# Gate maps of the first half: the multiply from VectorE to GpSimd, with a copy out of PSUM on ScalarE

**Profiler page.** How to read it: one execution, slowest core, us unless ns; L and a number is a source line. 1 busy time by engine, 2 the same in 40 slices (tenths; PEclk the granted TensorE clock), 3 DMA queues, 4 the chain that set the end, 5 groups by cost and what they waited for, 6 DMA issues and landing times.

```text
span 3838.2 us, 50457 instructions
## 1 busy us (share of the span) xinstructions
PE 3503.9 (91%) x13798; PEld 2242.7 (58%) x13798; DVE 2625.1 (68%) x5586; ACT 990.7 (26%) x2151; POOL 1381.8 (36%) x1220
## 2 busy tenths in 40 slices
PE   6998998999868999989979889989997589999997
PEld 4555445777754458874445554457766544688643
DVE  5656016899898677877556641279898977777765
ACT  2333112323353003330023330123333620133100
POOL 0000002454333656666400000034444246656763
PEclk8998999999978999999989989999998899999998
DMA  6322215888757999999952222168877589999997
GB/s 248 137 99 76 98 62 188 316 308 326 270 171 244 405 395 396 362 369 386 355 211 104 98 82 104 51 254 331 309 273 265 181 297 396 404 382 372 389 388 314
DMA packets 274016, 999.73 MB, mean 260 GB/s; under 512 B 31353, under 2 KB 48249, under 8 KB 262785
## 3 DMA queue, kind: packets, MB, share of 16 engines
q0 software_dynamic: 153600, 553.72, 38.2%
q1 hardware_dynamic: 120194, 443.42, 30.8%
HBM read 971.85 MB, written 25.17 MB: 260 GB/s over the span
## 4 chain that ended last, share of the span: by engine, by line
PE 76%; DVE 12%; issue 3%; ACT 2%; DVEq 2%; DMA 2%; another core or an unknown queue 1%; ACTq 0%; POOL 0%; SPq 0%; POOLq 0%
PE ps L610 23%; PE ps L563 18%; PE ps L803 9%; PE ps L553 5%; PE ps L530 5%; PE ps L521 3%; PE ps L618 3%; DVE arena L1446 2%; PE ps L498 2%; DVE mod L1466 2%; DVE mod L1452 2%; PE ps L641 1%; PE ps L664 1%; PE ps L719 1%
## 5 line engine op out<-in xcount | busy, mean ns | idle before, releaser
L1186 POOL DMA_INDIRECT arena<-in_u_dram,idx x512 | 652.8, 1275 | 1011.1 <-issue 658.4
L563 PE MATMUL ps<-hT,mod 128*128 128x256 f32 x4096 | 929.8, 380 | 1.2 <-issue 1.1
L610 PE MATMUL ps<-arena 128*128 128x512 f32 x2048 | 879.8, 592 | 3.7 <-ACT hT L981 3.7
L1186 POOL DMA_INDIRECT arena<-in_v_dram,idx x512 | 631.7, 1234 | 617.0 <-DVE mod L1452 363.5
L563 PEld LDWEIGHTS ps<-hT,mod 128*128 128x128 f32 x4096 | 760.9, 191 | 95.6 <-issue 2.1
L1446 DVE CUSTOM_DVE_ANT_0 arena<-arena 128x1024 f32<-128x1024 f32 x512 | 617.8, 1224 | 232.0 <-DMA arena<-in_u_dram,idx 213.5
L1452 DVE SCALAR_TENSOR_TENSOR mod<-arena,mod 128x1024 f32<-128x1024 f32 x512 | 657.2, 1284 | 125.4 <-DMA arena<-in_v_dram,idx 93.2
L610 PEld LDWEIGHTS ps<-arena 128*128 128x128 f32 x2048 | 389.0, 190 | 492.2 <-issue 492.1
L997 ACT COPY mod<-ps 128x512 f32<-128x512 f32 x512 | 276.7, 589 | 522.8 <-PE ps L553 436.1
L553 PE MATMUL ps<-const,arena 128*128 128x128 f32 x2048 | 271.2, 275 | 20.0 <-ACT mod L997 11.5
L553 PEld LDWEIGHTS ps<-const,arena 128*128 128x128 f32 x2048 | 237.2, 141 | 56.8 <-ACT mod L997 21.0
(11 more groups left out here) (211 smaller groups left out, 3534.9 us busy)
## 6 DMA issues: line engine op xcount, KB each, us to landing
arena<-in_u_dram SPq DMA_DIRECT2D x256, 512.0 KB
arena<-in_v_dram SPq DMA_DIRECT2D x256, 512.0 KB
arena<-in_ada_w_dram SPq DMA_DIRECT2D x56, 1024.0 KB, 5.0
arena<-in_w_qkv_dram SPq DMA_DIRECT2D x48, 512.0 KB, 5.7
arena<-in_w_m_dram SPq DMA_DIRECT2D x16, 1536.0 KB, 6.8
arena<-in_w_q_dram SPq DMA_DIRECT2D x32, 576.0 KB
gate_scratch<-hT SPq DMA_DIRECT2D x64, 256.0 KB
hT<-gate_scratch POOLq DMA_DIRECT2D x128, 128.0 KB
```

What stands on the lines that cost most here:

```text
L563: last = pe.matmul(ps[:, 6 + tile // 2 % 2, tile % 2 * NT:(tile % 2 + 1) * NT], u_turned[:, tile % 2, k * P:(k + 1) * P], hT[:, k, DT0:SEQ ...
L610: last = pe.matmul(ps[:, 2 * c + n, :], act_t[:, e, c * P:(c + 1) * P], stream[:, slot, n * 512:(n + 1) * 512], start=(half == 0 and e == ...
L1186: pool.indirect_dma_start(out=ring[:, r % RING, :], out_offset=None, in_=table, in_offset=bass.IndirectOffsetOnAxis(ap=idx[:, j % 4, k:k + ...
```

**Timings so far.**

- time, median of 3: 3851.61 us (3826.61 to 3861.5)
- profiled execution: 3839.92 us, span 3838.2 us
- busy PE / DVE / ACT / POOL: 91% / 68% / 26% / 36% of the span
- chain that ended last, PE / DVE: 76% / 12%
- gate maps, layer 0: about 1055 to 1198 us of the span

**Computes.**

```python
s_top, i_top = lax.top_k(scores, 16)                       # per half key
best, pos = lax.top_k(s_top[..., 0, :, None] + s_top[..., 1, None, :], 16)
gates = jax.nn.softmax(best, axis=-1)
a = jnp.einsum('cd,ced->ce', h, jnp.take(u, idx, axis=0))
act = jax.nn.gelu(a, approximate=False) * gates
out = jnp.einsum('ce,ced->cd', act, jnp.take(v, idx, axis=0))
```

**Patch.** VectorE's `gate_batch` goes away. ScalarE copies the first half of each map into one of two SBUF tiles (`gate_now`, in the place of `g_row`), then the second half as before. GpSimd multiplies the first half into the activations, between its row gathers. TensorE may write a bank again when both copies are done (`gt_done`, `gs_done`), where before it waited for VectorE's multiply and ScalarE's copy. The first sum over v still waits for all multiplies.

```diff
-                        pe.wait_ge(S["gm_done"], b + 1)
+                        pe.wait_ge(S["gt_done"], b + 1)
...
             def keep_batch(l, b):
...
-                act.wait_ge(S["gm_done"], NB * l + b + 3)
+                act.wait_ge(S["g_done"], NB * l + b + G_START + 1)
+                park()
+                act.wait_ge(S["gm_done"], NB * l + b + 1)
+                park()
+                halves = ps[:, bank:bank + 2, :].rearrange("p a (t h i) -> p (a t) h i", t=4, h=4)
+                act.copy(gate_now[:, b % 2, :].rearrange("p (t h i) -> p t h i", t=BATCH, h=2),
+                         halves[:, :, 0:2, :]).then_inc(S["gt_done"], 1)
...
+                def gate_batch(b):
+                    pool.wait_ge(S["gt_done"], NB * l + b + 3)
+                    park()
+                    acts = act_t[:, :, BATCH * b:BATCH * (b + 1)]
+                    pool.tensor_tensor(acts, acts, gate_now[:, b % 2, :].rearrange("p (t i) -> p i t", t=BATCH),
+                                       ALU.mult).then_inc(S["gm_done"], 1)
...
                         r = TOPK * n + k
+                        if r in range(G_ROW + RING, G_ROW + RING + NB):
+                            gate_batch(r - G_ROW - RING)
...
-            def gate_batch(l, b):
-                bank = G_BANK[b % 2]
-                dve.wait_ge(S["g_done"], NB * l + b + G_START + 1)
-                park()
-                acts = act_t[:, :, BATCH * b:BATCH * (b + 1)]
-                gate = ps[:, bank:bank + 2, :].rearrange("p a (t i) -> p (a t) i", t=4)[:, :, 0:HALF]
-                dve.tensor_tensor(acts, acts, gate.rearrange("p t i -> p i t"), ALU.mult).then_inc(S["gm_done"], 1)
...
                 for b in range(NB):
                     columns(l, b)
-                    if b >= 1:
-                        gate_batch(l, b - 1)
                     rows(l, G_ROW + b, min(G_ROW + b + 1, G_END))
-                gate_batch(l, NB - 1)
```

More of the change, by code:

```diff
@@ L206, in build @@
         peer_sum = mod[:, 0:GCH, :]
+        gate_now = g_row[:, :].rearrange("p (a n) -> p a n", a=2)
         pre = g_row[:, 0:ND * 3 * P].rearrange("p (a b c) -> p a b c", a=ND, b=3)
@@ L254, in build @@
             "query0_done qst0_ev sc0_done sc0_ev query_done qst_ev sc_done sc_ev topk_done gate_exp dots_done gelu_done "
-            "row_used st_used ut_done ut_ev a_used a_ev iota_mm iota_ev td_done exp_t_done pre_done pt_done pq_ev p_done q_done g_done gm_done gs_done kept_used "
+            "row_used st_used ut_done ut_ev a_used a_ev iota_mm iota_ev td_done exp_t_done pre_done pt_done pq_ev p_done q_done g_done gm_done gt_done gs_done kept_used "
             "x_out x_back out_sq out_ready out_done "
@@ L980, in keep_batch @@
                     park()
-                act.copy(kept[slot].rearrange("p h (t i) -> p t h i", t=BATCH),
-                         ps[:, bank:bank + 2, :].rearrange("p a (t h i) -> p (a t) h i", t=4, h=4)[:, :, 2:4, :]
-                         ).then_inc(S["gs_done"], 1)
+                act.copy(kept[slot].rearrange("p h (t i) -> p t h i", t=BATCH), halves[:, :, 2:4, :]).then_inc(S["gs_done"], 1)
             def unit_gates(l, j):
@@ L1210, in _ @@
             for name, n in (("layer_done", 1), ("norm_gain", 1), ("dq_ready", 1), ("dk_ready", 1),
-                            ("merged_done", 2), ("row_used", RING), ("gm_done", 2), ("gs_done", 2), ("kept_used", KEPT), ("g_done", G_START)):
+                            ("merged_done", 2), ("row_used", RING), ("gm_done", 2), ("gt_done", 2), ("gs_done", 2), ("kept_used", KEPT), ("g_done", G_START)):
                 dve.sem_inc(S[name], n)
```

**Forecast.** VectorE was taken to pace the gate maps at 4.50 us a batch. Losing its 0.68 us multiply but stopping some 1.1 us gives about 4.95 us; 64 batches at 0.45 us more cost 29 us: 3880 us, range 3808 to 3897.

**After the run.** New time over old: 1.0146, so slower.

The changed kernel took 3894.45 us (median of 10 runs, 3881.86 to 3914.47), the kernel before 3833.51 us (median of 10, 3826.61 to 3861.5). The ratio is 1.0146, 95% interval 1.0115 to 1.0178: about 56 us slower (the two medians by themselves lie 61 us apart). The profiled execution of the changed kernel has a span of 3889.6 us, against 3838.2.

A forecast was written before the change was run, and what follows sets the result against it.

The forecast's parts named there:

- That the stage's loss reaches the end: Gate maps, 32 batches in each of two layers: VectorE sets the pace, TensorE behind is full, so any loss reaches the end.
- That GpSimd's multiply keeps VectorE from running: Gate maps: VectorE's SBUF-reading work mostly stops during GpSimd's two-operand multiply, some 1.1 us of an estimated 1.35 us.
- The price of a batch: Gate maps: a batch goes from 4.50 to about 4.95 us, 0.45 us more; 64 batches cost 29 us.
- the likeliest of the three outcomes, within 1%: Whole kernel: time within 1% of the kernel before, given chance 0.55; faster by over 1% had 0.18.
- slower by over 1%: Whole kernel: changed kernel over 1% slower than the kernel before, given chance 0.27.
- That ScalarE's second copy has room: Gate maps: a second copy of about 0.59 us brings ScalarE to 3.4 to 3.7 us, below VectorE's new 3.82 us.
- The strongest way to the other side, both engines side by side: Gate maps: VectorE and GpSimd run together, a batch takes about 3.85 us, about 40 us come back, 3812 us.

**Why the prediction was right, and which term was too small.**

**The main cause.** The change moved a multiply from VectorE to GpSimd. The kernel became slower because VectorE, which sets the pace of the stage of the gate maps, stands still for nearly as long as GpSimd's new multiply runs, about 1.3 us of 1.5 us, and gets only some 0.55 us of work taken off. In the kernel before, VectorE took 4.50 us a batch (4.16 us in the second half of the stage, where the gathered row is a row of u). With the change a batch takes 5.31 us on average (4.93 us with a row of u). With the same copies and waits but no multiply on GpSimd it took 3.98 us (3.56 with a row of u), the stage 124 us instead of 165.5 us, and the kernel was 1.0% faster than the kernel before (ratio 0.9904, 0.9856 to 0.9952) where the full change is 1.5% slower (1.0146, 1.0115 to 1.0178).

**That the stage's loss reaches the end: right.** The prediction took the stage of the gate maps, 32 batches in each of two layers, to be paced by VectorE, with a full TensorE behind it that waits for the last multiply. The stage grew by 21.9 and 25.7 us, together 47.6 us of the 51.4 us between the two profiled spans. The other 3.8 us is what remains of larger differences that cancel: from the end of the first stage to the start of the second the changed kernel was 16.5 us quicker, from there to the end 19.0 us slower, and it came to the first stage 1.3 us later. These stretches scattered by as much among the experiments (1736 to 1779 us and 752 to 769 us) with no relation to GpSimd's multiply; what moves them was not looked into, so the two spans by themselves would not settle this step. Four kernels with repeated times do: against the kernel before, both stages together were 35.3 us shorter with no multiply on GpSimd, 30.2 us shorter with writes in its place, 6.1 us longer with half of it and 47.6 us longer with all of it, and the times by their ratios were about 37 and 30 us shorter, 7 and 56 us longer, each the stages' figure within its interval.

**That GpSimd's multiply keeps VectorE from running: right, and now shown.** The prediction expected that VectorE's column builds, row sums and one-hot columns mostly stand still while GpSimd reads its two operands from SBUF. No row of the kernel before showed this, since GpSimd had no such instruction there. In the changed kernel the column build (VectorE's 128x1024 comparison that opens a batch), at most 1227 ns before, reaches 2552 ns, and five one-hot columns of 1.37 us take 3.06 us when a multiply runs beside them. Without the multiply all go back to their lengths. With half of it the loss halves (145 us of stage). With writes in its place, 963 ns each, the builds keep their 1.22 us and the stage takes 126 to 127 us; with a copy that reads one operand they are stretched to 1.62 us, and the stage takes 135 us. Row sums were not stretched (1282 ns at most); there GpSimd's multiply grew longer instead. So it is the read of SBUF by GpSimd that the column builds wait for. The Trainium skill ("SBUF — State Buffer", Who interferes with whom) states this: a VectorE instruction with two SBUF inputs contends, through an exclusive lock, with a GpSimd instruction that reads SBUF, and not with one that only writes. The builds' longest agree: 2552 ns with the multiply, 1620 ns with the copy, 1269 ns with the writes.

**The price of a batch: too small.** The prediction set the loss at 0.45 us a batch, from a stop of 1.1 us and a gain of 0.65 us, which made 29 us and a forecast of 3880 us. Measured was about 0.8 us (4.50 to 5.31 us), or 0.74 us by the length of the stages (47.6 us over 64 batches), and the kernel took 3894.45 us. So the loss was 48 us by the stages and about 56 us by the times, not 29 us, and that the time came within 15 us of the forecast is partly luck: the 29 us were added to 3851.61 us, the median of three runs, and from the 3833.51 us that ten runs gave they would have led to 3862.5 us, 32 us too low. The measured time lies 2.5 us below the upper end of the range, 3897 us, and the likeliest of the three outcomes, within 1%, did not come; slower by over 1%, which had 0.27, did. Three parts of that term were off. The multiply took at least 1.48 us, not the 1.35 us estimated from a select of a quarter of its size. The stop was about 1.3 us, not 1.1: VectorE has hardly any gap in which the multiply could hide (0.28 us a batch). And the removed multiply gave back 0.52 to 0.6 us, not its listed 0.68 us: a batch went from 4.50 to 3.98 us, from 4.16 to 3.56 us with a row of u, since the listed lengths of neighbouring instructions overlap a little (the multiply of 0.68 us began at 1103.10 us, the row sum behind it at 1103.70 us).

**That ScalarE's second copy has room: right.** The change gives ScalarE a second copy in each batch. Two copies and the one-hot work were put at 3.4 to 3.7 us, just below VectorE's new pace. Without the multiply VectorE still set the pace at 3.98 and 3.56 us, busy for 48.90 of 50 us, and ScalarE kept up, busy for 43.56 us.

**The strongest way to the other side, both engines side by side: wrong here**, but its number was near: it priced a gain of about 40 us, and the kernel without the multiply, where nothing stops VectorE, gained 37 us (0.96% of 3868.4 us).

**What to carry to other kernels.**

Work that is moved from VectorE to GpSimd while VectorE sets the pace saves time only if VectorE is rid of more than it then stands still. Where its instructions met a GpSimd instruction that reads SBUF, it stood still in this kernel for half to nine tenths of that instruction: 0.33 of 0.61 us for a copy, 0.65 of 0.83 us and 1.30 of 1.48 us for multiplies, the last for a gain of 0.55 us. So put the GpSimd instruction's whole length on VectorE's side of the sum as a first estimate. A busy share near full doesn't show the loss: in the same 50 us VectorE was busy for 48.07 us with 70 instructions, and for 48.90 us with 103 of the same kinds without the multiply on GpSimd. Count the instructions, and compare the longest duration of one operation with its shortest.

**What the runs showed of the hardware.**

VectorE's sums over gathered rows were never stretched in the stage; they took 1282 ns at most. GpSimd's multiply grew longer beside them, even where it is listed as the first to begin. The timeline of the changed kernel shows one.

```profile
1094.84 0.60 DVE L1480 TENSOR_SCALAR mod<-iota,h_row 128x128 f32<-128x128 f32 x2
...
1095.24 2.76 POOL L1186 TENSOR_TENSOR arena<-arena,g_row 128x512 f32<-128x512 f32 x1 [3.20 <-ACT g_row L982]
1095.35 1.28 DVE L1466 SCALAR_TENSOR_TENSOR mod<-arena,mod 128x1024 f32<-128x1024 f32 x1
...
1096.90 2.19 DVE L1475 TENSOR_TENSOR cos_sin<-iota,h_row 128x1024 f32<-128x1024 f32 x1 [0.28 <-issue]
```

The multiply begins while a one-hot column is under way, and the row sum that is listed 0.11 us later takes its usual 1.28 us. The multiply is listed with 2.76 us where its shortest instance took 1.48, as if it had waited for the row sum; which of the two asked first the listed starts do not settle. The column build that comes next is listed with 2.19 us, about 1 us more than alone. The mean of 1831 ns for the multiply therefore holds waits, and VectorE's busy time holds its waits. From the shortest multiplies of 256 and 512 elements per partition, 833 and 1483 ns, each product costs GpSimd an estimated 2.5 ns beyond a fixed 0.2 us. The 1483 ns are 2.2 times the 0.68 us that VectorE took for the same products, with one operand from PSUM. The Trainium skill ("GPSIMD Engine Reference", Performance versus the Vector engine) has an addition of two inputs of 2048 elements at 1.96 times VectorE's time; the ratio here is near it.

With writes of GpSimd in the multiply's place, column builds and row sums stayed as they were (1269 and 1286 ns at most), but some one-hot columns were listed with up to 1195 ns, where 341 is the median. The stage was 3.4 and 1.7 us longer than with no multiply there, so most of this did not reach the pace.
